# Output matrices of a state space scan built by ScalarE and VectorE in place of GpSimd, and the low rank norm placed after the fifth scan tile

## What was changed

The last doubling stage of layer 0's turn table moves from GpSimd to VectorE (`last_turns`), ahead of the copy of the row scales. The four products behind the output matrices become 32 scaled copies on ScalarE for each layer (`factor_c`), 8 before and 24 after the second pair of scan inputs. The three sums move to VectorE, behind scan tile 2 (`ssm_outputs`). In layer 0 the low rank norm moves from behind tile 2 to behind tile 4, as in layer 1. GpSimd keeps the other table stages.

```diff
@@ gpsimd, build_turns
                     if l == 0 and k == 3:
-                        pool.wait_ge(row_scales_ready, upto(l, row_scales_ready, TT))
+                        continue
@@ gpsimd
-            def ssm_outputs(l):
-                pool.wait_ge(c_loaded, upto(l, c_loaded, 16))
-                f_re, f_im, less_re, less_im = (bc(ssm_par[:, l, i, :], 2, 2 * GRP) for i in (1, 2, 3, 4))
-                c_re, c_im = craw[:, 0, :, :], craw[:, 1, :, :]
-                for i, (c, f) in enumerate(((c_re, f_re), (c_im, f_im), (c_re, less_im), (c_im, less_re))):
-                    pool.tensor_tensor(cprod[:, i, :, :], c, f, ALU.mult).then_inc(pool_chain, done.add())
...
-                for dst, first, second, op in ((0, 0, 1, ALU.subtract), (1, 1, 0, ALU.subtract), (2, 2, 3, ALU.add)):
-                    pool.tensor_tensor(planes[dst], cprod[:, first, :, :], cprod[:, second, :, :], op).then_inc(ssm_c_sbuf, 1)
@@ scalar
+                def factor_c(tiles):
+                    act.wait_ge(c_loaded, upto(l, c_loaded, 16))
+                    act.wait_ge(first_factors_ready, 2)
+                    for j in tiles:
+                        for i in range(2):
+                            act.activation(cprod[:, 2 * i:2 * i + 2, j, :], craw[:, :, j, :], ACT.Copy,
+                                           scale=ssm_par[:, l, 1 + i, j:j + 1]).then_inc(c_factored, 1)
+                bu_out(0)
+                factor_c(range(STILES // 4))
+                bu_out(1)
+                factor_c(range(STILES // 4, STILES))
+                qkv_out(0)
+                bu_out(2)
+                qkv_out(1)
@@ vector
+                def last_turns():
+                    dve.wait_ge(turns_built, 1)
+                    n = 8
...
+                    for i, (a, b) in enumerate(((0, 0), (1, 1), (0, 1), (1, 0))):
+                        TTN(part[i], old[a], base[b], ALU.mult).then_inc(dve_chain, done.add())
+                    dve.wait_ge(dve_chain, done.n)
+                    TTN(turn_tab[:, :, 0, :, n:2 * n], part[0], part[1], ALU.subtract).then_inc(dve_chain, done.add())
+                    TTN(turn_tab[:, :, 1, :, n:2 * n], part[2], part[3], ALU.add).then_inc(dve_chain, done.add())
+                    dve.wait_ge(dve_chain, done.n)
+                if l == 0:
+                    last_turns()
                 dve.wait_ge(scale_row_psum, upto(l, scale_row_psum, 1))
                 dve.tensor_copy(scale_row, bank(4, 0, SEQ)).then_inc(scale_row_sbuf, 1)
...
+                def ssm_outputs():
+                    dve.wait_ge(c_factored, upto(l, c_factored, 2 * STILES))
+                    if l:
+                        dve.wait_ge(down_free[3], l * B_USES[3])
+                    re_re, im_re, re_im, im_im = (cprod[:, i, :, :] for i in range(4))
+                    planes = [cT[:, i, :, :].rearrange("p m (q s) -> p (m q) s", s=2 * GRP) for i in range(3)]
+                    TTN(planes[0], re_re, im_im, ALU.subtract).then_inc(ssm_c_sbuf, 1)
+                    TTN(planes[1], im_im, re_re, ALU.subtract).then_inc(ssm_c_sbuf, 1)
+                    STT(out=planes[2], in0=re_im, scalar=-1.0, in1=im_re, op0=ALU.mult, op1=ALU.subtract).then_inc(ssm_c_sbuf, 1)
...
                     cosines(ROPES).then_inc(dve_chain, done.add())
-                    lora_scale()
+                ssm_outputs()
                 tile(3)
                 tile(4)
-                if l:
-                    lora_scale()
+                lora_scale()
                 tile(5)
```

More of the change, by code:

```diff
@@ L191, in build @@
         c_loaded = of_layer("c_loaded", 16)
+        c_factored = of_layer("c_factored", 32)
         squares = of_layer("squares", 2)
@@ L719, in build_turns @@
                     pool.wait_ge(pool_chain, done.n)
-            def ssm_outputs(l):
-                pool.wait_ge(c_loaded, upto(l, c_loaded, 16))
-                f_re, f_im, less_re, less_im = (bc(ssm_par[:, l, i, :], 2, 2 * GRP) for i in (1, 2, 3, 4))
-                c_re, c_im = craw[:, 0, :, :], craw[:, 1, :, :]
-                for i, (c, f) in enumerate(((c_re, f_re), (c_im, f_im), (c_re, less_im), (c_im, less_re))):
-                    pool.tensor_tensor(cprod[:, i, :, :], c, f, ALU.mult).then_inc(pool_chain, done.add())
-                pool.wait_ge(pool_chain, done.n)
-                if l:
-                    pool.wait_ge(down_free[3], l * B_USES[3])
-                planes = [cT[:, i, :, :].rearrange("p m (q s) -> p (m q) s", s=2 * GRP) for i in range(3)]
-                for dst, first, second, op in ((0, 0, 1, ALU.subtract), (1, 1, 0, ALU.subtract), (2, 2, 3, ALU.add)):
-                    pool.tensor_tensor(planes[dst], cprod[:, first, :, :], cprod[:, second, :, :], op).then_inc(ssm_c_sbuf, 1)
             pool.wait_ge(first_theta_turned, 2)
@@ L737, in _ @@
             pool.drain().then_inc(turns_built, 1)
-            pool.wait_ge(first_factors_ready, 2)
             for l in range(DEPTH):
-                ssm_outputs(l)
                 if l + 1 < DEPTH:
@@ L1237, in u_out @@
                     TTN(uT[:, m, :], bank(U_BANKS[m], 0, SEQ), scale_row, ALU.mult).then_inc(u_sbuf, 1)
+                def last_turns():
+                    dve.wait_ge(turns_built, 1)
+                    n = 8
+                    part = [turn_tmp[0][:, i, 0:2 * STILES * n].rearrange("p (h j n) -> p h j n", h=2, j=STILES) for i in range(4)]
+                    old = [turn_tab[:, :, i, :, 0:n] for i in range(2)]
+                    base = [bc(cossin[:, i, 0:BASES * DEPTH * STILES].rearrange("p (h b l j) -> p h b l j", h=2, b=BASES // 2, l=DEPTH)[:, :, 3, 0, :], 3, n)
+                            for i in range(2)]
+                    for i, (a, b) in enumerate(((0, 0), (1, 1), (0, 1), (1, 0))):
[6 more added lines that the diff above has]
+                    last_turns()
                 dve.wait_ge(scale_row_psum, upto(l, scale_row_psum, 1))
```

## The computation

```python
lam_bar = jnp.exp(lam * dt)
b_bar = ((lam_bar - 1.0) / lam)[..., None] * b
bu = jnp.einsum('blgi,gpi->blgp', uf, b_bar)
_, states = lax.associative_scan(_scan_combine, (a, bu), axis=1)   # a = lam_bar
y = jnp.einsum('blgp,gip->blgi', states, c).real + d_skip * uf
...
q = rmsnorm(q_c, q_lora_g) @ w_uq      # the low rank norm
kv = rmsnorm(kv_c, kv_lora_g) @ w_ukv
```

## The kernel as it stood

| what | value |
|---|---|
| time, median of 3 runs | 876.74 us (876.57 to 877.95) |
| the profiled execution | 877.48 us, span 875.6 us |
| TensorE matmul, VectorE, ScalarE, GpSimd busy | 771.3, 393.1, 193.0, 41.5 us |
| mean granted TensorE clock | 0.975 |
| 36 to 155 us (layer 0's scan): TensorE busy in the windows 36:54, 54:80, 80:110, 110:155 | 17.74, 24.75, 26.81, 40.18 us |
| granted clock in these four windows | 1.00, 1.00, 0.94, 1.00 |
| 465 to 590 us (layer 1's scan): TensorE busy in 465:500, 500:545, 545:590 | 34.48, 43.39, 42.54 us |
| VectorE busy in 110:155 and in 545:590 | 43.43 and 43.39 us |
| layer 0: first scan input, attention projection's start | 21.10 and 156.91 us |
| layer 1: the same | 453.73 and 585.25 us |

### One profiled run, no edit

One profiled execution on the slowest core, in us unless ns is written; L12 is line 12 of the kernel. 1 busy time (PEld: TensorE's weight loads), 2 busy tenths in 40 slices (PEclk: granted clock), 3 DMA queues, 4 the chain that ended last, 5 costly groups with the idle time before them and its releaser, 6 DMA issues.

```text
span 875.6 us, 10291 instructions
## 1 busy us (share of the span) xinstructions
PE 771.3 (88%) x4048; PEld 381.6 (44%) x4048; DVE 393.1 (45%) x923; ACT 193.0 (22%) x477; POOL 41.5 (5%) x94
## 2 busy tenths in 40 slices
PE   6998989999989997587789999999999899877676
PEld 5554444544545443133265444545445444333222
DVE  5999999522242111011159999991315211111101
ACT  4133334411221111000031342443014111110001
POOL 4400000500000000000030000000000000000000
PEclk9999999999999999899999999999999999998999
DMA  9644121397699999999982442224795999999996
GB/s 341 244 192 188 31 94 72 107 393 312 253 376 424 427 426 424 427 427 423 424 329 97 192 193 97 97 96 182 302 418 214 405 426 427 425 426 428 427 424 250
DMA packets 26916, 259.64 MB, mean 297 GB/s; under 512 B 3312, under 2 KB 3568, under 8 KB 7152
## 3 DMA queue, kind: packets, MB, share of 16 engines
q1 hardware_dynamic: 26576, 258.85, 72.1%
q10 hardware_dynamic: 288, 0.08, 0.1%
HBM read 257.87 MB, written 1.05 MB: 296 GB/s over the span
## 4 chain that ended last, share of the span: by engine, by line
PE 38%; DVE 29%; DMA 26%; issue 5%; ACT 2%; POOL 0%; SPq 0%; DVEq 0%; POOLq 0%
DMA ringA<-in_w_gate_up 9%; DMA arena<-in_w_gate_up 8%; PE psum L2080 8%; PE psum L2001 6%; PE psum L1668 6%; DMA arena<-in_w_down_end 5%; DVE arena L1320 4%; PE psum L2066 4%; DMA ringA<-in_w_mixing 3%; DVE arena L1339 3%; PE psum L1885 3%; DVE arena L1331 3%; PE psum L2096 2%; DVE arena L1332 2%; DVE ringB L1348 2%
## 5 line engine op out<-in xcount | busy, mean ns | idle before, releaser
L1833 PE MATMUL psum<-ringA,hT 128*128 128x512 f32 x256 | 113.1, 595 | 0.5 <-issue 0.5
L2080 PE MATMUL psum<-ringA,arena 128*32 128x512 f32 x640 | 81.4, 648 | 29.7 <-DMA ringA<-in_w_gate_up 24.6
L1577 DVE SCALAR_TENSOR_TENSOR arena<-arena,psum 128x256 f32<-128x256 f32 x16 | 6.7, 421 | 177.2 <-ACT arena L1031 177.2
L1668 PE MATMUL psum<-ringA,arena 128*128 128x512 f32 (+1 forms) x176 | 72.5, 568 | 2.8 <-ACT arena L896 1.4
L1833 PEld LDWEIGHTS psum<-ringA,hT 128*128 128x128 f32 x256 | 47.7, 191 | 57.0 <-issue 57.0
L2066 PEld LDWEIGHTS psum<-arena 128*128 128x128 f32 x512 | 59.3, 194 | 22.0 <-issue 22.0
L2066 PE MATMUL psum<-arena 128*128 128x128 f32 x512 | 62.3, 280 | 5.2 <-issue 4.0
L2080 PE MATMUL psum<-arena 128*32 128x512 f32 x384 | 48.0, 630 | 19.4 <-DMA arena<-in_w_gate_up 16.0
L2080 PEld LDWEIGHTS psum<-ringA,arena 128*32 128x32 f32 x640 | 21.9, 114 | 85.8 <-issue 61.2
L2001 PE MATMUL psum<-ringA,hT 128*128 128x512 f32 x128 | 57.2, 598 | 1.7 <-ACT hT L984 1.2
L2105 PE MATMUL psum<-arena 128*128 128x512 f32 x112 | 50.5, 594 | 1.9 <-DVE arena L1589 1.9
(11 more groups left out here) (253 smaller groups left out, 1006.3 us busy)
## 6 DMA issues: line engine op xcount, KB each, us to landing
ringA<-in_w_gate_up SPq DMA_DIRECT2D x40, 2048.0 KB, 22.2
arena<-in_w_gate_up SPq DMA_DIRECT2D x24, 2048.0 KB, 21.7
ringA<-in_w_mixing SPq DMA_DIRECT2D x42, 1024.0 KB, 7.2
ringB<-in_w_down SPq DMA_DIRECT2D x10, 2048.0 KB, 20.1
arena<-in_w_down SPq DMA_DIRECT2D x6, 2048.0 KB, 24.5
ssm_w<-in_w_down SPq DMA_DIRECT2D x6, 1024.0 KB, 28.9
hT<-in_w_down SPq DMA_DIRECT2D x6, 1024.0 KB, 27.1
x<-in_w_down SPq DMA_DIRECT2D x4, 1024.0 KB, 18.9
```

The costliest lines, as they stand in the source:

```text
L1668: last = mm(dst, lhs(c), rhs(c), start=c == 0, stop=c == n - 1, **kw)
L1833: last = mm(bank(4 + g % 2), hT[:, c, tt * P:(tt + 1) * P], w[:, c, :], start=c == 0, stop=c == KC - 1)
L2080: last = mm(psum[e * SLOT:(e + 1) * SLOT, par, :], gathered[:, n, e * SLOT:(e + 1) * SLOT], half[:, e, :, c, :], start=n == 0, stop=n == K ...
```

## Expected

VectorE, almost gapless in both mixing sublayers, and TensorE beside it were taken as close to the limit, with TensorE bounding layer 1. Gains of 4.0 us in layer 0 and 1.0 in layer 1 sum to 5.0, giving 871.7 us (868.5 to 874.5).

## Timing with the edit

Change in run time: -0.73%.

The changed kernel took 870.75 us (median of 6 runs, 868.11 to 872.68) against 876.65 us for the kernel before in the same runs (874.17 to 877.95). The ratio is 0.9927, 95% interval 0.9912 to 0.9941, that is 0.6 to 0.9% faster. A ratio here isn't the quotient of two medians, and differs from it by up to 0.001. One execution with the norm put back took 2013.5 us; it counts in that kernel's median and not in its ratio. The profiled execution has a span of 869.5 us against 875.6.

The account below looks back on a forecast made before the run.

Parts of the forecast that it names:

- layer 1's term: Layer 1's mixing sublayer: VectorE gains 2.8 us, but TensorE bounds the layer, so 1.0 us reaches the end.
- The stretching: Scan tile 0 beside GpSimd against tile 1 without it: 6.2 us longer in layer 0, 4.8 us in layer 1.
- VectorE's own work: Layer 0: table stage on VectorE starts tile 0 some 0.8 us earlier; three added sums cost about 2.0 us per layer.
- TensorE's limit in layer 0: Layer 0: of VectorE's 5.0 us gain, 4.0 us get through; TensorE idled about 9.5 us, layer 1's pace allows 4.3.
- the norm's move: Layer 0: the low rank norm moves two tiles later, where its consumer comes later still; no time was given for it.
- The sum: Whole kernel: 4.0 us from layer 0 plus 1.0 us from layer 1 give 5.0 us; the expert stage shifts along.

## Review

### Why the forecast of a faster kernel was right, and which steps missed

The forecast was 871.7 us, between 868.5 and 874.5; measured were 870.75. The side and the size came out, but two steps of layer 0 missed, and layer 1's term is right in part by luck.

- **The main cause.** Building the scan's output matrices on GpSimd stretched VectorE's first scan tile in layer 0 from 7.4 to 13.7 us, tile start to tile start, and VectorE sets layer 0's pace: in the profile before it shows no idle time from 23 us to the end of the scan. Taking GpSimd out, and moving the low rank norm behind the fifth tile so that the time won isn't waited away, brings layer 0's attention projection from 156.91 to 151.16 us. With layer 0's matrices put back on GpSimd it starts at 155.22, and the ratio goes from 0.9927 to 0.9978.
- **The stretching was sized rightly.** The forecast took 6.2 us from tile 0 against tile 1; it measured 6.24. Sums of 128x256 with both inputs in SBUF took 0.42 us alone and 1.15 to 1.48 beside GpSimd's operations, which took 5.24 us for four products and 4.67 for three sums:

```profile
23.31 5.24 POOL L727 TENSOR_TENSOR arena<-arena,ssm_par 128x512 f32<-128x512 f32 x4 [0.63 <-POOL turn_tab L718]
28.63 4.67 POOL L733 TENSOR_TENSOR ssm_w<-arena 128x512 f32<-128x512 f32 x3
```

The Trainium skill's page "SBUF — State Buffer", section "Who interferes with whom", says that a VectorE instruction with two SBUF inputs contends with a GpSimd instruction that reads SBUF, and that the port pair they share is an exclusive lock. The trace agrees: VectorE's operations come out near the length of one GpSimd operation (1.3 us a product, 1.6 us a sum), rather than slower in proportion to their own (operations of 128x512 went from 0.69 to 1.42 and 1.75 us). That the end of the overlap is the cause is shown by the kernel with GpSimd put back; that the port is the reason is not tested beyond this agreement.

- **VectorE's own work was slightly overpriced.** The forecast had an earlier start of 0.8 us and sums of 2.0 us; measured were 1.23 and 1.81. So VectorE won 5.66 us in layer 0 where 5.0 was forecast.
- **Wrong: TensorE's limit in layer 0.** The forecast let 4.0 us of layer 0's gain through, since TensorE had 9.5 us of idle time there and layer 1 looked like the floor. But more than half of that idle time was the result of VectorE's pace, and went with it: the waits for turned states fell from 3.6 to 0.6 us, two waits of 0.8 and 1.1 us ahead of attention's transposes are gone, and the output matmuls that had followed the longest wait took 1.93 us instead of 3.62. 5.75 us came through. From first scan input to projection layer 0 now takes 129.45 us, less than the 131.5 of layer 1 that was taken for the floor. The 0.6 us by which TensorE's first scan input came later was absorbed; with the table stage back on GpSimd that input came early again, and the projection came 0.96 us later.
- **Missed: the norm's move is a condition of the gain.** The forecast called it harmless, because its consumer comes later still, and never asked for its producer. The norm waits for ScalarE's sums of squares, which were ready between 49.4 and 50.2 us, with VectorE relieved or not. Before, they were ready at 49.6 us, VectorE arrived at 50.6, and the wait was invisible; relieved of GpSimd it arrives at 43. With the norm behind the third tile in the changed kernel VectorE waited 7.04 us and the ratio was 1.0007; with the norm's move alone on the kernel before it was 1.0007 as well, and with the matrices' move alone 1.0003. The two together gave 0.9940 without the table stage's move.
- **Layer 1: the limit was right, the size is in part luck.** The forecast had 1.0 us of VectorE's 2.8, since TensorE bounds layer 1. VectorE's gain there was 2.4 us (tile 0 took 7.3 us instead of 11.55, less 1.8 us of sums), and the profile shows 1.06 us from first scan input to projection, with VectorE now waiting 1.3 us for TensorE. That TensorE bounds it holds: the five kernels without GpSimd in layer 1 all took 130.42 to 130.50 us. But what the change gains against that isn't fixed. Three kernels with GpSimd in layer 1 took 132.09, 131.52 (the kernel before) and 130.50 us. The last of them is the kernel before with only layer 0's norm moved: there TensorE's matmuls ahead of the scan took 6.22 us instead of 4.58, so VectorE's tile 0 began later beside GpSimd and was stretched less. So the change gains about 1.1 to 1.6 us in layer 1 where these matmuls take 4.58 us, and by that one trace nothing where they are slow. In the profiled changed kernel they were slow: its 130.46 us stand against 130.50, not against 131.52. The total can't tell: with layer 1's matrices back on GpSimd the ratio was 0.9937 (0.9923 to 0.9951), an interval that overlaps with the changed kernel's.
- **The sum.** Forecast were 4.0 + 1.0 = 5.0 us; layer 0 up to its projection and layer 1's scan measured 5.75 + 1.06 = 6.81, and the medians differ by 5.9. The expert stages between and behind differed by -2.12 and +1.41 us in the profiled pair. Of the -2.12, 1.69 us are the slower matmuls ahead of layer 1's scan (6.27 us against 4.58), and the 1.06 us exist beside them for the reason just told: together they are -0.6 us, so layer 1 gave the profiled pair nothing, and its gain is layer 0's.

### What to carry to other kernels

When an engine is to be relieved, list each wait it reaches afterwards with the time at which its producer is done: a wait that shows no idle time before can be the next limit, here 7 us of it. Two edits that are each worth nothing can be worth 0.6% together, so a neutral trial of one of them isn't evidence against it until the trace shows where the time stopped. And idle time of the second busiest engine is no cap on the gain when the first one causes it.

### What the runs showed of the hardware that wasn't expected

TensorE's matmuls ran slower after its longer waits. In layer 0 the second group of 32 output matmuls takes 1.93 us at full clock. Before the change it came after a wait of 2.93 us and took 3.62; after a wait of 1.04 us, with layer 0's matrices on GpSimd, it took 1.93. TensorE's timelines of those two kernels, the kernel before first:

```profile
87.63 3.62 PE L1867 MATMUL psum<-ringB,ssm_w 128*32 128x256 f32 x32 [2.93 <-DVE ringB L1348]
```

```profile
85.98 1.93 PE L1904 MATMUL psum<-ringB,ssm_w 128*32 128x256 f32 x32 [1.04 <-DVE ringB L1374]
```

Three other kernels had a wait of 2.89 to 3.73 us there (with the norm moved alone, with the matrices moved alone, and with the norm put back), and took 2.44 to 3.64. From 80 to 110 us the mean granted clock was 0.94 before and 1.00 after, and from 89 to 91 us it was 0.50 before: 1.2 instead of 2.4 GHz. Since VectorE set the pace, this cost nothing by itself: 27 us later TensorE waited 0.8 us for VectorE again, and with the norm moved alone, where the next 32 gate matmuls too took 15.84 us instead of 14.00, the projection still started at 156.79 us.

Ahead of layer 1's scan the same 20 matmuls took 4.58 us in four of the eight traces and 6.22 to 6.27 in the other four, the changed kernel among the latter:

```profile
441.72 6.27 PE L1719 MATMUL psum<-hT,ringA 128*128 128x256 f32 x20 [2.26 <-issue]
```

The kernel before had 4.58 there after an idle time of 2.31 us, longer than the 2.26 here, so the idle time ahead of it alone doesn't decide it. The granted clock from 441 to 445 us was 0.73 in the changed kernel and 1.00 before. What the kernel before had instead was a slow stretch a little earlier, in layer 0's last down projections: 0.72 from 431 to 437 us, against 1.00 in the changed kernel. So it was in three of the four kernels with 4.58 us; the fourth had no slow stretch in either place. With one trace for each kernel, whether the change has a part in these 1.69 us stays open.
